# Storing the hidden tile in the same pass of the transfer queue, ahead of the next weight load

**Profile.** How to read it: one execution, slowest core, us unless ns; L and a number is a source line. 1 busy time by engine, 2 the same in 40 slices (tenths; PEclk the granted TensorE clock), 3 DMA queues, 4 the chain that set the end, 5 groups by cost and what they waited for, 6 DMA issues and landing times. The chain is left out here.

```text
span 2830.3 us, 39729 instructions
## 1 busy us (share of the span) xinstructions
PE 2500.7 (88%) x13948; PEld 2269.6 (80%) x13948; DVE 1907.3 (67%) x3630; ACT 1312.8 (46%) x2480; POOL 318.2 (11%) x346
## 2 busy tenths in 40 slices
PE   5999999995669996888887979679999996999998
PEld 4899989994557775888875758579989995888887
DVE  6689879984768886766644343387798874565464
ACT  4464434443558873555334123255555543333342
POOL 0110000004720002112002313200000000000000
PEclk7999999997879997898799989889999998999999
DMA  3453433436600003232235665455545546446474
GB/s 118 132 170 125 160 101 121 133 114 176 200 33 12 12 12 117 77 138 85 106 118 170 186 213 177 156 177 168 172 138 172 168 140 241 156 157 216 156 237 150
DMA packets 337120, 396.85 MB, mean 140 GB/s; under 512 B 28800, under 2 KB 274432, under 8 KB 331968
## 3 DMA queue, kind: packets, MB, share of 16 engines
q1 hardware_dynamic: 303408, 371.72, 41.2%
q10 hardware_dynamic: 33552, 23.04, 2.5%
HBM read 269.38 MB, written 124.55 MB: 139 GB/s over the span
## 5 line engine op out<-in xcount | busy, mean ns | idle before, releaser
L389 PE MATMUL proj_ps<-x_hi,win_hi 128*128 128x384 f32 x1064 | 364.1, 342 | 35.7 <-DVE win_lo L573 20.8
L389 PE MATMUL proj_ps<-x_lo,win_hi 128*128 128x384 f32 x1064 | 361.4, 340 | 0.0
L389 PE MATMUL proj_ps<-x_hi,win_lo 128*128 128x384 f32 x1064 | 361.1, 339 | 0.0
L2390 PE MATMUL ff_ps<-ffx_hi,w_hi 128*128 128x384 f32 x896 | 303.9, 339 | 37.4 <-DVE w_lo L2461 28.2
L2390 PE MATMUL ff_ps<-ffx_lo,w_hi 128*128 128x384 f32 x896 | 302.6, 338 | 0.0
L2390 PE MATMUL ff_ps<-ffx_hi,w_lo 128*128 128x384 f32 x896 | 302.4, 337 | 0.0
L2751 PE MATMUL y_ps<-w_hi,hid_hi 128*128 128x512 f32 x672 | 262.7, 391 | 21.7 <-DVE w_lo L2828 21.7
L2751 PE MATMUL y_ps<-w_lo,hid_hi 128*128 128x512 f32 x672 | 262.4, 390 | 0.0
L2751 PE MATMUL y_ps<-w_hi,hid_lo 128*128 128x512 f32 x672 | 262.4, 390 | 0.0
L389 PEld LDWEIGHTS proj_ps<-x_hi,win_hi 128*128 128x128 f32 x1064 | 204.1, 192 | 39.5 <-DVE x_lo L577 21.2
L2824 DVE TENSOR_TENSOR hid_lo<-hid_raw,hid_hi 128x1024 fp32r<-128x1024 f32 x84 | 102.8, 1224 | 193.1 <-ACT hid_hi L2763 193.1
(11 more groups left out here) (305 smaller groups left out, 5533.7 us busy)
## 6 DMA issues: line engine op xcount, KB each, us to landing
s_hq_s<-ff_stage SPq DMA_DIRECT2D x32, 1344.0 KB, 6.2
hid_raw<-s_hq_s SPq DMA_DIRECT2D x84, 512.0 KB, 4.3
win_raw<-in_w_in SPq DMA_DIRECT2D x38, 1024.0 KB, 5.4
w_raw<-in_w_ff_in SPq DMA_DIRECT2D x32, 1024.0 KB, 5.5
pack_in<-s_dn_s SPq DMA_DIRECT2D x24, 1024.0 KB, 7.8
w_raw<-in_w_ff_out SPq DMA_DIRECT2D x16, 1024.0 KB, 6.9
w_part<-in_w_ff_out SPq DMA_DIRECT2D x16, 1024.0 KB, 7.2
s_gate_s<-proj_stage SPq DMA_DIRECT2D x32, 384.0 KB, 5.9
```

Of the source, the lines that this page charges most:

```text
L389: mm = pe.matmul(out, w[:, q, k], x[:, q, k], start=k == 0 and first == 0, stop=k == KH - 1 and first == 2)
L2390: mm = pe.matmul(out, w[:, q, k], x[:, q, k], start=fresh and k == 0 and first == 0, stop=k == KH - 1 and first == 2, skip_group_check=not ...
```

**Starting point.**

- time, median of 3 runs: 2836.02 us (2832.11 to 2836.54)
- the profiled execution: its time, its span: 2832.11 us, 2830.3 us
- TensorE matmuls busy, of the span: 2500.7 us (88%)
- VectorE busy: 1907.3 us (67%)
- ScalarE busy: 1312.8 us (46%)
- `ff_in`: first weight load to last store issued: 1832.1 to 2344.4 us
- TensorE waiting for the low part of a weight in `ff_in`: 28.2 us

**Computes.**

```python
D_MODEL, D_FF = 1024, 4096
def trunk(x, ...):
    ...                                   # token mixers: attention and gated DeltaNet
    x = x + rms_norm(mix, ln1_post_g[l])
    hid = jnp.square(jax.nn.relu(rms_norm(x, ln2_pre_g[l]) @ w_ff_in[l]))    # this product: ff_in
    x = x + rms_norm(hid @ w_ff_out[l], ln2_post_g[l])                       # next phase: ff_out
    return x
```

**Modification.** In the loop of SyncE each pass j issued the load of the weights of step j+2 and then the store of the hidden tile of step j-1. Now pass j issues the load of step j+2 and then waits for the sums of the hidden tile of step j and stores that tile. So the store of step j stands ahead of the load of step j+3, where it stood behind it. The transfers themselves, their sizes and the conditions that they wait for are the same; the store of the last step, which stood behind the loop, is now part of it, and the store of step 0 now stands ahead of the loads of the second half of the tokens.

```diff
-                def store(u, j, f, half):
-                    sp.wait_ge(s["h_sum"], j * 4 + 4)
-                    sp.dma_start(io["hq_s"][half][:, :, :, bass.ds(f, 1), :].rearrange("o m p a j -> p (o m) (a j)"),
-                                 stage[:, u, H11:HS4 + 1].rearrange("p o m j -> p (o m) j")).then_inc(stored[u], 16)
-
                 load_w(0, 0)
                 load_x(0, X11)
                 for quad in (X21, X22, X12):
...
                         sp.wait_ge(s["x_lo"], Q)
                         for quad in range(4):
                             load_x(1, quad)
-                    if known(j, NJ):
-                        store(1 - u, j - 1, NJ - 1, 0)
-                    elif not known(j, 0):
-                        store(1 - u, j - 1, j - 1 - NJ * half, half)
+                    sp.wait_ge(s["h_sum"], j * 4 + 4)
+                    f = j - NJ * half
+                    sp.dma_start(io["hq_s"][half][:, :, :, bass.ds(f, 1), :].rearrange("o m p a j -> p (o m) (a j)"),
+                                 stage[:, u, H11:HS4 + 1].rearrange("p o m j -> p (o m) j")).then_inc(stored[u], 16)
                 steps(sp, step)
-                store(1, 2 * NJ - 1, NJ - 1, 1)
                 for u in range(2):
                     sp.wait_ge(stored[u], 16 * NJ)
```

**After the run.** The edit cost 1.7% of the run time.

The changed kernel takes 2886.00 us (median of 4 runs, 2879.23 to 2889.22) against 2836.28 us before: a ratio of 1.0171 with a 95% interval of 1.0144 to 1.0197, so it is slower by 1.7%, clear of the noise. The profiled execution has a span of 2877.7 us against 2830.3 us.

A forecast was written before the change was run, and what follows sets the result against it. The prediction took TensorE to bound the steady phase before, and a 15.9 us store-and-load loop after; 34 us from 25 steps plus 2 to 3 us at the start gave about +37 us, so 2872 us, range 2852 to 2892.

The forecast's parts named there:

- TensorE bounds the phase and the weight load had about 8.8 us to spare: Steady part of the phase: TensorE busy 150.00 of 150 us, step 14.56 us; weight load lands with about 8.8 us spare.
- Store and load are in flight together and share the DMA engines' rate, so that the load lands 10.1 us after the store's issue: SyncE's transfers: 2.42 MB at 290 GB/s take 8.3 us, plus about 1.7 us start and completion; load lands about 10.1 us after.
- its loop: Weight sums, 5.8 us, store, 10.1 us, next weight sums: 15.9 us in all against 14.56 us a step before.
- its sum: Whole kernel: 34 us from steps at TensorE's pace and 2 to 3 us at the start, about +37 us.
- The delay doesn't fade, since the next store hangs on the weight sums: Steady steps: VectorE stalls and the next store depends on it, so about 1.35 us is lost a step.
- its 25 steps: Some 25 of the 32 steps run at TensorE's pace and should pay the delay, 34 us.
- Steps around the change of halves absorb their delay: The slower steps around the change of halves should absorb their delay; no cost was added for them.
- The start costs 2 to 3 us more: Start of the phase: tokens' loads of the second half fall between a waiting load and store, adding 2 to 3 us.
- The way in which the time might have stayed, a queued load that lands within 8.8 us of the store's issue: Enough overlap of queued load and store: nothing stalls, time stays at 2836 us; chance of no change 0.09.

**Why the prediction was right, and where its sizes were off.**

**The main cause.** Putting the store of the hidden tile ahead of the next weight load in SyncE's queue makes the load land 9.6 us after its issue instead of 5.5, and it also leaves some 6 us later. Together this closes a loop that is longer than TensorE's step: start of the weight sums, 5.50 us, store issued, 10.3 to 11.1 us, load landed and next weight sums. Three such loops in a row took 48.30 us, 16.10 us each, against 14.56 us a step before. The phase that holds the change, `ff_in`, went from 519.6 to 560.2 us by it. With the load just as late but ahead of the store, steps are 14.56 us and the kernel takes 2842.96 us against 2840.24 us of the kernel before. With one seventh of the store's bytes taken out the phase loses 22.4 us instead of 40.6, and with three sevenths taken out it loses nothing.

**TensorE bounds the phase and the weight load had about 8.8 us to spare: right.** Before, TensorE worked for 150.00 of 150 us. A load issued 5.8 us into the step, ahead of the store, landed 6.6 us later and still cost nothing, so most of the slack is shown to be there.

**Store and load are in flight together and share the DMA engines' rate, so that the load lands 10.1 us after the store's issue: right in that the load waits for the bytes of both, short in size.** They did not share: the store landed after 6.9 us, against 6.2 before, and the load's pieces of 1 KB moved behind the store's of 512 B. For the load this comes to the same. The share of the DMA engines was 0.95 to 1.00 from the store's first bytes until the load was nearly through. Three times in a row, though, the weight sums that wait for the load began 10.41, 10.25 and 11.12 us after the store's issue, 10.6 on average. The prediction took 290 GB/s, the rate of a store alone in the kernel before; with both in flight 235 to 299 GB/s were seen, and taking out 0.197 MB gave 0.71 us a step, 278 GB/s. It also added 1.7 us for start and completion, where its own figures give 6.2 - 4.7 = 1.5 us. With 1.5 us its loop would have been 15.7 us, 1.1 us a step too long, and its sum about +30 us: this slip brought the forecast nearer to the measured time by luck. For the order in one queue, the Trainium skill, page DMA: Bandwidth & Descriptors, section Queues, rings and completion order, says that a DMA engine takes a queue's descriptors in their order and serves several queues in turns. The runs agree: the load landed after 9.6 us behind the store in one queue, and after 6.9 us when the store was in another, with 552 packets of each queue moved in the same 2.5 us.

**The delay doesn't fade, since the next store hangs on the weight sums: right.** 22 steps that lasted 14.5 to 14.6 us before paid 1.54 us each, as much in the second half of the tokens as in the first. The prediction had 1.35 us: its loop of 5.8 + 10.1 us was 0.3 us too long in its first part (5.50 measured) and 0.5 us too short in its second. For its 25 steps this makes 38.5 us in place of 34, the largest error of the sum. One of the 25 was no step at TensorE's pace: it took only 13.30 us before, behind the change of halves, and 16.76 us after, 1.9 us more than the others paid. The prediction counted it like the rest.

**Steps around the change of halves absorb their delay: right.** These four steps, of 70.3 us before, grew by 1.04 us together.

**The start costs 2 to 3 us more: wrong, it was 0.7 us.** The prediction reckoned with the tokens' loads of the second half, which now fall between a weight load and a store. They do, and the last of them landed 2.9 us after that store's issue. But the two steps concerned grew by 3.75 us (16.42 + 16.85 against 15.02 + 14.50 us), where two ordinary ones would have grown by 3.1. Such a difference lies within the spread of the ordinary steps (15.5 to 16.8 us).

**Left out: slack ahead of TensorE.** VectorE could be late by a little before TensorE noticed: from the last weight sums to TensorE's last matmul of the phase it was 27.8 us before and 26.5 after, and so the stretch from the last weight sums to the next phase was 1.3 us shorter (38.54 against 39.87 us). So `ff_in` as a whole grew by 40.6 us, where +37 us was forecast, and the time of 2872 us was 14 us under the measured 2886.

**Some 9 of the 49.7 us between the medians are not in `ff_in`, and not in the forecast.** In the profiled pair the other phases took 6.8 us more: 8.2 us more ahead of `ff_in`, where the two programs do the same work and no changed transfer has yet run, and 1.5 us less behind it. Over six profiles the time of the other phases rose from 2302.7 to 2326.1 us in the order in which the mean granted clock fell, from 0.939 to 0.928. At one and the same mean clock (0.930, 0.931, 0.933 and 0.934, on average at each) the changed kernel took 38 to 44 us more, which agrees with the 40.6 us; at 0.934 it was 2836.70 us before and 2879.48 after. Why one execution is granted less clock than another is not shown by any run.

**The way in which the time might have stayed, a queued load that lands within 8.8 us of the store's issue: didn't happen** at 1344 KB, where the load landed 10.0 to 11.5 us after it. It does for the most part with 768 KB in front (8.0 to 9.2 us), where the steps are 14.56 us on average, and it does at full size in two queues, where the load landed after 6.9 us.

**What to carry to other kernels.**

In a queue with loads that someone waits for and stores that nobody waits for soon, put the load first: the pair moved the same bytes in about the same time either way (the second of the two landed some 10 us after the first was issued), but load first cost nothing and store first cost 1.54 us in each of 22 regular steps. To size such a change, draw the loop from the consumer's start through the wait of the store and both transfers back to the consumer, and compare its length with the step; below it nothing is lost, above it the whole excess is lost in every step. Take the time of the two transfers from a trace with both in flight, not from the rate of one alone: here 290 GB/s for the store alone gave 10.1 us where 10.6 were measured.

**What the runs showed of the hardware beyond this.**

Issuing a large transfer behind another held SyncE for longer, by the size of the first. The weight load took 0.38 us to issue with nothing in front, 2.25 to 2.96 us right behind a store of 1344 KB (3.77 us once, with the tokens' loads in front as well), 1.57 to 2.30 us behind one of 1152 KB (3.22 us once, likewise), and 0.38 to 0.79 us behind one of 768 KB. The store behind a load of 1024 KB took 0.41 to 0.44 us in most steps, and 0.80 us at most. In this kernel SyncE had nothing else to do, and the DMA engines were full meanwhile (share 0.95 to 1.00), so the time was not lost. What it would cost an engine that also computes, no run here shows.

The rate of one and the same store was not fixed either. Alone in the queue it moved 290 GB/s in the kernel before, at a full share of the DMA engines. Behind the load, in the kernel with the load as late but ahead, it moved 348 GB/s from 2207 to 2209 us, when the load was nearly through. No run shows why.
